# VectorE's order inside a unit of the mix layers' attention: the rounds of best keys behind the normalised sums

## What was changed

In VectorE's loop over the units the extra work moves from ahead of `emit` of the unit before to behind it. `dve_run` is called with extra work only for the six units of a mix layer. `between(2 * n)` is empty for n = 0 to 5 there, and at n = 0 nothing is emitted. ScalarE's and TensorE's orders stay.

```diff
             for n, u in enumerate(units):
                 dve_max(u)
                 dve_sink(u)
-                behind_scores(n)
                 between(2 * n)
                 if n:
                     units[n - 1].emit(units[n - 1])
+                behind_scores(n)
                 between(2 * n + 1)
             between(2 * len(units))
             units[-1].emit(units[-1])
```

## The program it belongs to

```python
for l in range(2):
    h = x @ w_in[l]                                   # all queries, keys, values
    o_a = sliding_window_sink_attn(rope(a_q), rope(a_k), a_v, sinks)   # 8 heads: the units W
    # indexer: score = sum_h w_h * relu(q_idx_h . k_idx); top 64 keys of every token
    score = where(causal, score, -inf); _, idx = top_k(score, 64)
    o_b = softmax(q . k[idx] / 8) @ v[idx]            # 4 heads: the units S
    o_c = mla_attn(...)                               # 4 heads: the units C
    x = layer_norm(ALPHA * x + concat(o_a, o_b, o_c) @ w_out[l])
    x = layer_norm(ALPHA * x + moe_ffn(x, ...))
```

## Where the time went without the edit

| what | value |
|---|---|
| three runs, us | 1108.59, 1116.19, 1116.25 |
| profiled execution, us | 1107.54 (span 1106.2) |
| busy: TensorE, VectorE, ScalarE | 96%, 80%, 67% |
| chain that ended last: TensorE, VectorE, ScalarE, issue | 51%, 33%, 9%, 5% |
| six units, first mix layer: maxima of unit 0 start at | 594.94 us |
| same, Y of unit 3 starts at | 624.35 us |
| second mix layer, the same two | 881.02 us, 910.45 us |

### One profiled run, no edit

The page is one execution under the profiler, slowest core; times in us unless marked ns, Lnnn a source line. Parts: engine busy times, 40 slices in busy tenths (PEclk is TensorE's granted clock), DMA queues, the critical chain, the costliest instruction groups (busy, mean ns, idle before and its releaser), DMA issues.

```text
span 1106.2 us, 14600 instructions
## 1 busy us (share of the span) xinstructions
PE 1062.0 (96%) x5485; PEld 912.9 (83%) x5485; DVE 886.0 (80%) x1473; ACT 743.9 (67%) x1318; POOL 0.2 (0%) x4
## 2 busy tenths in 40 slices
PE   9999999999998999999999999999989999999996
PEld 6788888888887888888988788888877879788885
DVE  5756857878678878667688779999977886899996
ACT  6756576566566766686555557998846555699893
POOL 0000000000000000000000000000000000000000
PEclk9999999999999999999999999999999999999998
DMA  9954445444434555526531428999855241599991
GB/s 348 331 177 155 157 163 178 153 152 154 151 114 153 190 190 192 202 78 223 157 123 68 154 77 270 363 382 369 309 159 201 77 153 39 192 343 378 384 374 43
DMA packets 131283, 223.36 MB, mean 202 GB/s; under 512 B 6016, under 2 KB 76416, under 8 KB 130944
## 3 DMA queue, kind: packets, MB, share of 16 engines
q1 hardware_dynamic: 127600, 215.40, 56.5%
q10 hardware_dynamic: 3600, 6.89, 1.9%
HBM read 221.23 MB, written 1.05 MB: 201 GB/s over the span
## 4 chain that ended last, share of the span: by engine, by line
PE 51%; DVE 33%; ACT 9%; issue 5%; DMA 1%; SPq 0%; DVEq 0%; ACTq 0%
DVE wL L449 14%; PE bank L508 12%; PE bank L510 12%; PE bank L509 12%; ACT wH L441 3%; PE bank L889 3%; PE bank L825 2%; DVE mx L836 1%; PE bank L657 1%; ACT S L848 1%; PE bank L874 1%; PE bank L2337 1%; DVE qkv L2018 1%; DVE sm L766 1%; DMA mem_rows<-in_mem 1%
## 5 line engine op out<-in xcount | busy, mean ns | idle before, releaser
L449 DVE TENSOR_TENSOR wL<-ring,wH 128x1024 fp32r<-128x1024 f32 (+1 forms) x316 | 375.0, 1211 | 103.5 <-ACT wH L441 102.7
L441 ACT ACTIVATE wH<-ring 128x1024 fp32r<-128x1024 f32 (+1 forms) x316 | 318.6, 1044 | 19.7 <-PE bank L510 16.9
L508 PE MATMUL bank<-wH,hTH 128*128 128x512 f32 (+2 forms) x592 | 228.6, 386 | 3.9 <-DVE wL L449 2.9
L509 PE MATMUL bank<-wL,hTH 128*128 128x512 f32 (+2 forms) x592 | 222.3, 375 | 0.0
L510 PE MATMUL bank<-wH,hTL 128*128 128x512 f32 (+2 forms) x592 | 222.3, 375 | 0.0
L508 PEld LDWEIGHTS bank<-wH,hTH 128*128 128x128 f32 x592 | 111.9, 189 | 19.4 <-DVE wL L449 5.2
L510 PEld LDWEIGHTS bank<-wH,hTL 128*128 128x128 f32 x592 | 111.9, 189 | 14.2
L509 PEld LDWEIGHTS bank<-wL,hTH 128*128 128x128 f32 x592 | 112.0, 189 | 13.3 <-issue 0.5
L508 PE MATMUL bank<-wH,xgH 128*128 128x512 f32 x256 | 102.4, 400 | 2.4 <-DVE wL L449 2.2
L509 PE MATMUL bank<-wL,xgH 128*128 128x512 f32 x256 | 98.5, 385 | 0.0
L510 PE MATMUL bank<-wH,xgL 128*128 128x512 f32 x256 | 98.5, 385 | 0.0
(11 more groups left out here) (294 smaller groups left out, 1842.3 us busy)
## 6 DMA issues: line engine op xcount, KB each, us to landing
ring<-in_w_in_a SPq DMA_DIRECT2D x44, 1024.0 KB, 5.1
ring<-in_w_out SPq DMA_DIRECT2D x20, 1024.0 KB, 4.8
ring<-in_w_down SPq DMA_DIRECT2D x20, 1024.0 KB, 7.0
ring<-in_w_gate SPq DMA_DIRECT2D x36, 512.0 KB, 5.6
ring<-in_w_up SPq DMA_DIRECT2D x36, 512.0 KB, 7.1
ring<-in_w_in_b SPq DMA_DIRECT2D x14, 1024.0 KB, 5.2
ring<-in_w_in SPq DMA_DIRECT2D x8, 1024.0 KB, 5.3
ring<-in_w_mem_kv SPq DMA_DIRECT2D x7, 1024.0 KB, 5.5
```

Source lines behind the costliest of these rows:

```text
L441: act.e.activation(quarter_parts(q)[0], quarter_in_ring(q), COPY).then_inc(w_high, 1)
L449: dve.e.tensor_tensor(lo, quarter_in_ring(q), hi.bitcast(F32), SUB).then_inc(w_low, 1)
L508: pe.e.matmul(o, a[0], high, start=first, stop=False)
L509: pe.e.matmul(o, a[0], low, start=False, stop=False)
```

## On the chip

The edit cost 1.2% of the run time.

| | before | changed |
|---|---|---|
| median of 20 runs each, us | 1109.71 | 1124.22 |
| lowest to highest, us | 1106.15 to 1116.49 | 1116.16 to 1129.67 |
| profiled execution: span, us | 1106.2 | 1123.4 |
| its mean granted TensorE clock | 0.991 | 0.975 |

The ratio of changed to before is 1.0115, with a 95% interval from 1.0093 to 1.0137: slower by some 10 to 15 us. The prediction was 1118.5 us in a range of 1110 to 1122, with a chance of 0.04 for slower by over 1%. The sign was right, the size was not.

The account below looks back on a forecast made before the run. It took VectorE to bound the mix layers' six-unit stretch, with TensorE waiting 1.28 us for Y. Unit 5's scores starting 1.5 us later in two layers gave 3 us more; it predicted 1118.5 us, range 1110 to 1122.

Parts of the forecast that it names:

- VectorE bounds the stretch, and in unit 3 it loses about 1.3 us to the wait for the values: VectorE, unit 3: Y waits for unit 2's values until 617.35 us, the two rounds follow, later work starts about 1.3 us later.
- In unit 4 Y comes 0.65 us earlier, and the mask 3.1 us later: VectorE, unit 4: Y starts near 623.7 instead of 624.35 us; rounds and mask end at 626.85 instead of 623.75.
- In units 1 and 2 nothing changes: VectorE, units 1 and 2: the order swaps with little wait, so no effect was expected.
- Unit 5's scores start 1.5 us later, and two layers give 3 us: TensorE, unit 5: the first score matmul needs the later mask, starting about 1.5 us later; two mix layers cost 3 us.
- the rival way, in which slack absorbs the delay: TensorE after the mask: slack absorbs its delay, the 1.28 us wait shrinks by 0.65 per layer, about 1115 us; no separate chance.
- behind them TensorE is nearly full, so little is made up: TensorE behind unit 5's scores: almost no idle time to recover the delay of about 1.5 us per mix layer.

## Looking back

### Why the prediction was wrong

**The main cause.** The change makes TensorE wait longer in each mix layer, 0.61 us for Y (the normalised sums) of unit 3 and 2.13 us for the mask of unit 5's scores instead of 1.28 us for Y, and TensorE then spends more of the run at its lower clock level (a granted clock of 0.50, 1.2 instead of 2.4 GHz). With nine matmuls by zero put into the wait for the mask in both layers, and nothing else different from the changed kernel, the ratio to the kernel before fell from 1.0115 to 1.0011 (0.9981 to 1.0042). With the wait filled in the first or the second mix layer alone it was 1.0068 and 1.0058. The rest is the later mask itself, 3.6 us between runs at the same clock.

**VectorE bounds the stretch, and in unit 3 it loses about 1.3 us to the wait for the values.** Right: Y of unit 2 started at 617.42 us after 1.29 us of idle time.

**In unit 4 Y comes 0.65 us earlier, and the mask 3.1 us later.** Right: Y of unit 3 started at 623.71 and the mask ended at 626.89 us, against 624.35 and 623.75 before. Unit 4 alone is enough for it: with only its rounds and mask behind the sums the kernel had the same wait of 2.13 us and a ratio of 1.0089 (1.0056 to 1.0122). With only units 1 to 3 changed it was 1.0035 (1.0014 to 1.0055).

**In units 1 and 2 nothing changes.** Right in the first layer, where unit 3's last row ahead of the sums (L858) starts at 615.55 instead of 615.51 us. In the second layer of the changed kernel's profile it did not hold: at the low clock the values came late, and VectorE waited 3.87 us for them in unit 1:

```profile
900.42 0.42 DVE L896 TENSOR_TENSOR Y<-bank,sm 128x256 f32<-128x256 f32 x1 [3.87 <-PE bank L889]
```

**Unit 5's scores start 1.5 us later, and two layers give 3 us.** The delay was right, 1.7 us in the first layer's trace. As a direct cost the 3 us are borne out too, and the rival way, in which slack absorbs the delay, is not. At a mean granted clock of 0.980, four runs of the kernel before had a mean of 1116.6 us (1116.41, 1116.51, 1116.55, 1117.03), and four of the changed kernel 1120.2 us (1120.04, 1120.06, 1120.26, 1120.34): 3.6 us more at the same clock. The two sets come from different series. The forecast itself does not follow from this sum: 3 us on the known median of 1116.19 us are 1119.2, not 1118.5.

**The step that failed** is the end of the sum: "behind them TensorE is nearly full, so little is made up", and then twice 1.5 us as the whole price. It priced TensorE's idle time by its length and took the matmuls behind it at full speed. The traces show otherwise. Behind the wait, unit 5's eight score matmuls took 2.09 us in the changed kernel and 1.14 us when the wait was filled. They took 2.09 us in the profile of before too, behind its wait of 1.28 us, but there the clock was back at once behind them, while in the changed kernel the product's first matmuls (L508, L509) were still slow. Before:

```profile
626.31 2.09 PE L825 MATMUL bank<-kI,qI 64*128 64x256 f32 x8
628.99 0.46 PE L508 MATMUL bank<-wH,yT2H 128*128 128x512 f32 x1
629.28 0.38 PE L509 MATMUL bank<-wL,yT2H 128*128 128x512 f32 x1
```

and changed:

```profile
630.94 0.78 PE L508 MATMUL bank<-wH,yT2H 128*128 128x512 f32 x1
631.51 0.63 PE L509 MATMUL bank<-wL,yT2H 128*128 128x512 f32 x1
```

With the wait of 1.28 us filled in the kernel before, the eight took 1.14 us as well. So the wait of before had such a stretch behind it too, and the change made it longer. The mean granted clock was 0.985 for the kernel before (30 runs of one series) and 0.977 for the changed one (20 runs). In the kernel before alone, five runs at 0.991 had a mean of 1108.0 us and the four at 0.980 a mean of 1116.6, 8.6 us for 0.011, so the 0.008 between the kernels are worth about 6 us. With the 3.6 us of the direct delay this gives some 10 us, an estimate. These 30 and 20 runs are 10.8 us apart on average (1112.6 and 1123.5 us). The 20 runs of before in the measured comparison averaged 1110.6 us, so the difference there is 12.8 us. By this estimate the clock is the larger part.

The Trainium skill, on the page "TensorE: Matmul & The Clock Gate" (section "The HAM clock gate"), says that a gate halves TensorE's clock by how busy the engine has been, and that the same kernel can differ from run to run by how the gate's own timing falls against the kernel's start. The first agrees with the trace here, where the granted clock of a low stretch reads 0.50. As to the second, the unchanged kernel did run with mean clocks between 0.980 and 0.992, but no run here shows that the gate's timing is the cause.

**The range** was too narrow for the same reason. The three runs known beforehand, at 1108.6 and 1116.2 us, were taken as bounds, as if a change shifted the spread as a whole. The later runs of the same kernel show that this spread goes with the clock: those near 1108 us had 0.991, those near 1116.5 us 0.980. The change moved the mix of clocks as well as the work. The forecast also started from a median of 1116.19 us, and 20 runs gave 1109.71. That is why 1118.5 us missed the measured 1124.22 by 5.7 us only: the change itself was priced at 2 to 3 us and measured at 10 to 15, and the high starting point hid part of this by luck.

**What stays open.** A single wait of 2.49 us, in the kernel with units 1 to 3 changed alone, cost hardly any clock (0.983 on average in its runs), while 0.61 and 2.13 us with 0.6 us of work between them did (0.977). And low stretches came where no changed wait is near, as at 884 to 900 us. Filling the waits shows that their idle time brings more of them over many runs; what sets the place of each, and which pattern of waits brings them, is not shown.

### What to carry to other kernels

Work that hides one engine's wait loses that use when it moves behind the wait: ask of every move which wait the work covered, and who needs its result next. Here VectorE's rounds had covered its own wait for the values, and TensorE needed their mask more urgently than the sums. On a kernel bound by TensorE, the price of a new wait can be well above its length, as here (two delays of some 1.7 us cost 10 to 15 us), or close to it, as with the single wait of 2.49 us. Runs of one kernel that spread in steps are to be sorted by granted clock before a range is drawn from them and before two kernels are compared.

### What the runs showed of the hardware

TensorE's full-width matmuls by zero kept the granted clock up as real work does: the stretch 624 to 634 us went from 0.66 to 1.00. A low stretch can go on while TensorE is busy without a gap (10.00 of 10.00 us from 650 to 660 us in the changed kernel, at 0.50). In such a stretch small work grows too: twelve filler matmuls of the router (L517) took 2.87 us at full clock before and 5.41 us in the changed kernel. The router's stretch, which before took 14.4 us from its first turning to the gathering of the tokens in the first layer (643.42 to 657.82), took 19.7 us (646.19 to 665.85).
